# Scores of a pair of heads as two 64-column matmuls, forget row in two halves, own panels turned by transposes

## The chip, the cores and the metric

One Trainium2 chip, all 8 cores, each running the same program on 64 of the 512 tokens as its own, without communication between cores. The time is that of the slowest core in device microseconds (us), from launch to end; a profiled execution also gives each core's span from the first to the last instruction.

## The reference

One decoder layer on x of 512 x 2048 in float32: `h = rms_norm(x) * (1 + scale) + shift`, with shift, scale and gate from `silu(c) @ w_ada`; `proj = h @ w_in`, split into three groups of heads; their outputs, each times `silu(z)`, are joined and multiplied by `w_out`; the result is normed, gated and added to x.

```python
# short convolution, width 3, 4 tiles of 128 columns
y_a = gate_b * sum(conv_w[j] * shifted(gate_c * u, j))
# forgetting attention, 6 heads
cum = cumsum(log_sigmoid(f_logit + b_f))
sc  = q @ k.T * scale + cum[q] - cum[k];  causal softmax;  @ v
# native sparse attention, 6 query heads on 2 key/value heads: three softmaxes
#   compressed keys (31), selected blocks (with 512 tokens all 8 blocks are taken), window
sc  = q @ k.T * scale + t5_bias;  softmax;  @ v;   out = g0*o_cmp + g1*o_sel + g2*o_win
```

`cum[q]` is the same for all keys of a row and falls out of the softmax, so the kernel adds only `-cum[k]`.

## The kernel before

**Tiles.** A core computes the keys and values of all 512 tokens (they are needed by its own queries) and queries, gates and z of its own 64 tokens. Queries are paired: two heads of 64 tokens fill 128 partitions, so a score tile is 128 x 512. There are 12 jobs (`JOBS`): for each of three pairs of sparse-attention heads a selected, a window and a compressed score, and then three pairs of forgetting-attention heads. Pair 1 of the sparse heads has one head on each key/value head.

**The weight stream.** All weights come in an order written out by `load_order` (303 loads, mostly 512 KB), through `w_raw`, a ring of 11 slots; SyncE issues a load when the unit that held its slot has been used (`unit_used` from PE, `ada_used` from VectorE). "ada" loads are consumed by VectorE (L1144). The others are units of PE. Units of kind first, early, tile, panel and the own panels U and GC are split: ScalarE rounds to fp32r (`w_hi`, L908), VectorE or in the first part GpSimd takes the rest (`w_lo`, L1090, L1404), and PE makes three fp32r products (L587 to L589). The other own panels (L722), cmp (L733) and out (L743) run in plain fp32 with 64 stationary columns, two matmuls at a time on the two partition halves of one bank.

**Order.** `plan_tasks` hangs further work behind numbered units, and every engine walks the same list: own panel j is staged by ScalarE (`own_stage`, L1016), turned by PE three units later (`own_turn`, L747) into the PSUM bank `TURNED`, taken by VectorE (`own_turn`, L1210), then passed through silu (`silu_exp` on ScalarE, `silu` and `silu_end` on VectorE). The own panels of plain fp32 hold even steps of the contraction on partitions 0 to 63 and odd ones on 64 to 127; the turning product with `stack` (two identities, one under the other) adds the two halves. PE must see `turned` of the previous use before it writes the bank `TURNED` again. A job is: `score` on PE (L793), `bias` (maximum, on VectorE), `exp` on ScalarE, `weigh` on VectorE, `turn` on PE (four transposes, L823), `turn_out` on ScalarE, later `mix` on PE.

**Scores.** Pairs 0 and 2 of the sparse heads take one matmul with both heads' queries stationary (L819). Pair 1 takes two matmuls into the same 128 rows, each with 128 stationary columns of which the other head's 64 are zero (`qn_apart`, L816, L817); the forgetting heads do the same from `qf_apart` (L809), and a third fp32 matmul adds the forget row: `head_rows` (6 x 128, -1 at the head of each row) by `cum_T` (6 x 512, L810). `cum_T` is a ScalarE copy of what the task `cum` (L784) leaves in `TURNED`; one unit ("out") lies between that task and the first forget score (L793), which waits for it. `qn_apart` is cleared by GpSimd as its first instruction, `qf_apart` by VectorE after the last convolution tap, since its memory holds `u_T`, `conv_y` and `w2` before.

Of the kernel before, what the change touches and what calls it, by code (L numbers as in the profile page):

```python
# [24 lines left out]
F32 = mybir.dt.float32  # L25
F32R = mybir.dt.float32r
# [326 lines left out]
def layer_program(nc, x, x_own, own_cols, columns, b_forget, w2_k, w2_v, rel_bias, stream, consts, causal_in, onehot, out):  # L353
    ctx = ExitStack()
    with ctx:
# [11 lines left out]
        def row(names, offset):  # L367
            made = []
            for name, shape, dt in names:
# [21 lines left out]
            [("kf", [P, HF - KF_EARLY, S], F32), ("cum_T", [HF, S], F32), ("head_rows", [HF, PAIRS, P], F32),  # L391
# [13 lines left out]
        (yT, prob_T, prob, conv_z), o_s = row(  # L405
            [("yT", [P, KT, OWN], F32), ("prob_T", [P, 2 * S + P], F32), ("prob", [P, 2, S], F32),
             ("conv_z", [P, CT, OWN], F32)], o_mid)
        o = max(o_c, o_s, o_x)
        (qn, qn_apart, qf_apart, zs, ze, staged, bias_t, kf_early, ks, kw), o = row(
            [("qn", [P, HN, OWN], F32), ("qn_apart", [P, 2, P], F32), ("qf_apart", [P, HF, P], F32),  # L410
# [5 lines left out]
        (u_T, conv_y), o_conv = row([("u_T", [P, CT, HALO], F32), ("conv_y", [P, CT, HALO], F32)],  # L416
                                    end_of["qf_apart"] - 4 * HF * P)
        assert o_conv <= end_of["qf_apart"]
        w2 = at("w2", [P, 2, 2, HD], F32, end_of["qf_apart"] - 4 * HF * P)
# [25 lines left out]
        def sem(name):  # L445
# [15 lines left out]
        tile_done, own_staged, z_exp, panel_act, hid_staged, hid_exp, p_exp, f_exp, f_ln, y_sqd, y_std = (  # L461
            sem(n) for n in ("tile_done", "own_staged", "z_exp", "panel_act", "hid_staged", "hid_exp", "p_exp",
                             "f_exp", "f_ln", "y_sqd", "y_std"))
# [10 lines left out]
        apart_zero, pool_lo, h_ready, turned = (  # L474
            sem(n) for n in ("apart_zero", "pool_lo", "h_ready", "turned"))
# [109 lines left out]
        def _(pe):  # L585
# [161 lines left out]
            def own_turn(j, use):  # L747

                pe.wait_ge(own_staged, j + 1)
                c0 = GATES if j == GATE_PANEL else 0  # L750
                for t in range(len(OWN_PANELS[j][2])):
                    src = staged[:, j % 2, c0 + t * P:c0 + (t + 1) * P]
                    if j in (U_PANEL, GC_PANEL):
                        mm = pe.transpose(TURNED[:, t * HALO:(t + 1) * HALO], src[0:HALO, :], ident[0:HALO, 0:HALO])
                    else:
                        mm = pe.matmul(TURNED[:, t * OWN:(t + 1) * OWN], src, stack[:, 0:OWN], start=True, stop=True)  # L756
                if j == GATE_PANEL:
                    mm = pe.matmul(TURNED[:, 2 * OWN:2 * OWN + GATES], stack, staged[:, j % 2, 0:GATES],
                                   start=True, stop=True)
                mm.then_inc(turn_mm, 1)  # L760
# [140 lines left out]
        def _(act):  # L901
# [101 lines left out]
            for w in range(N_FIRST, NW):  # L1003
                for ahead in ISSUE[w]:
                    hi_half(ahead)
                for name, i in TASKS[w]:
# [38 lines left out]
                    elif name == "cum":  # L1045
                        turned_copy(TURN[name, i], cum_T[:, :], TURNED[0:HF, :])
# [31 lines left out]
        def _(dve):  # L1078
# [131 lines left out]
            def own_turn(j):  # L1210

                at_tile = lambda t, n: TURNED[:, t * OWN:(t + n) * OWN]
# [5 lines left out]
                elif j == GB_PANEL:  # L1218
                    ins = dve.tensor_tensor(conv_z[:, :, :].rearrange("p m q -> p (m q)"), at_tile(0, CT),
                                            conv_z[:, :, :].rearrange("p m q -> p (m q)"), ALU.mult)  # L1220
                else:
                    if j == GATE_PANEL:
                        dve.tensor_copy(gate[:, :], TURNED[:, 2 * OWN:2 * OWN + GATES])
# [4 lines left out]
                    for t, (kind, i) in enumerate(OWN_PANELS[j][2]):  # L1228
                        if kind == "z":
                            continue  # L1230
                        if kind == "qn":
                            if i // 2 == 1:
                                ins = dve.tensor_scalar(qn_apart[:, i % 2, i % 2 * OWN:(i % 2 + 1) * OWN], at_tile(t, 1),
                                                        SCALE, None, ALU.mult)
                            else:
                                ins = dve.tensor_scalar(qn[:, i, :], at_tile(t, 1), SCALE, None, ALU.mult)
                        else:
                            ins = dve.tensor_scalar(qf_apart[:, i, i % 2 * OWN:(i % 2 + 1) * OWN], at_tile(t, 1),
                                                    SCALE, None, ALU.mult)
# [6 lines left out]
            def conv_tap(tap):  # L1246
# [10 lines left out]
                if tap == CW - 1:  # L1257

                    fence(dve.memset(qf_apart[:, :, :], 0.0))
# [57 lines left out]
            for w in range(N_FIRST, NW):  # L1317
# [4 lines left out]
                for name, i in TASKS[w]:  # L1322
# [28 lines left out]
                    elif name == "logf":  # L1351
# [16 lines left out]
                        dve.tensor_tensor(fl[:, :, :], fl[:, :, :], fe[:, :, :], ALU.subtract).then_inc(logf_done, 1)  # L1368
                    elif name == "conv_y":
                        dve.wait_ge(silu_done, SILUS.index(ZA_PANEL) + 1)  # L1370
                        dve.tensor_tensor(yT[:, 0:CT, :], conv_z[:, :, :], zs[:, 0:CT, :], ALU.mult).then_inc(y_ready, 1)
# [24 lines left out]
        def _(pool):  # L1396
            pool.memset(qn_apart[:, :, :], 0.0).then_inc(apart_zero, 1)
# [134 lines left out]
```

## Time and profile before

| | |
|---|---|
| three runs | 525.29, 525.74, 529.18 us; median 525.74 |
| profiled execution | 522.57 us, slowest core's span 520.7 |
| spans of the 8 cores | 516.0 to 520.7 us |
| PE busy | 479.1 us, 92% of the span |
| PE weight loads | 321.7 us, 62% |
| VectorE busy | 289.3 us, 56% |
| ScalarE busy | 161.9 us, 31% |
| weights and inputs moved | 151.33 MB, mean 291 GB/s |
| granted TensorE clock | 0.984 on the slowest core |

The three runs scatter by 3.9 us; the profiled execution is 3.2 us under their median. A busy share is an average over stages with different limits, so the stage in which an instruction lies says more than its engine's share. The names PE, DVE, ACT, POOL and SP stand for TensorE, VectorE, ScalarE, GpSimd and SyncE. A plain fp32 matmul is recorded as two instructions, an fp32r one and a transpose as one. Own panels are turned at 226, 254, 283, 303 (the gate panel), 325 and 350 (U and GC), 373, 397, 416, 436 and 450 us; the scores of pair 1 stand at 341, 356 and 368 us, the forget scores at 457, 471 and 495 us.

### The profile page before, as it was taken

The numbers are of one execution on the slowest core, as the hardware profiler recorded it, in microseconds if no ns is written. First come the engines' busy times: TensorE is split into PE (matmuls) and PEld (weight loads), VectorE is DVE, ScalarE is ACT, GpSimd is POOL, SyncE is SP. The second block draws the span as 40 slices with busy tenths as digits, with TensorE's granted clock in tenths as the row PEclk, the third lists the DMA queues.
The fourth block names the chain that finished last, engine by engine and source line by source line (L and its number), as shares of the span: only waits on it lengthen the run. The fifth ranks groups of instructions, "written<-read, shape, count | busy, mean of one in ns | idle before, by whom it ended". The sixth has DMA issues, their size and how long they took to land.

```text
span 520.7 us, 6121 instructions; the slowest of 8 cores (516.0 to 520.7 us)
## 1 busy us (share of the span) xinstructions
PE 479.1 (92%) x2324; PEld 321.7 (62%) x2324; DVE 289.3 (56%) x474; ACT 161.9 (31%) x265; POOL 104.7 (20%) x53
## 2 busy tenths in 40 slices
PE   4666998999977999999999999999999999999995
PEld 1445876776765875566657667664566677646641
DVE  3899798879898151232225699856365242442112
ACT  3833424452434410030113265421112211231112
POOL 0055766767855700000000000000000000000000
PEclk9979999999999899999999999999999999999998
DMA  7999999989999777999996999979999979978891
GB/s 224 327 342 337 313 282 306 290 274 323 313 321 305 243 216 246 323 342 320 334 292 191 313 338 328 323 253 297 318 312 283 318 269 316 305 261 283 284 309 51
DMA packets 47031, 151.33 MB, mean 291 GB/s; under 512 B 5477, under 2 KB 6261, under 8 KB 46492
## 3 DMA queue, kind: packets, MB, share of 16 engines
q1 hardware_dynamic: 46780, 150.68, 89.7%
q8 instruction: 18, 0.29, 0.2%
q10 hardware_dynamic: 192, 0.27, 0.1%
q14 instruction: 9, 0.07, 0.0%
q0 software_dynamic: 32, 0.01, 0.0%
HBM read 150.39 MB, written 0.55 MB: 290 GB/s over the span
## 4 chain that ended last, share of the span: by engine, by line
PE 66%; DMA 14%; DVE 10%; issue 5%; ACT 3%; POOL 1%; SPq 1%; DVEq 0%; ACTq 0%
PE bank L722 12%; PE bank L587 12%; DMA w_raw<-stream 12%; PE bank L589 10%; PE bank L588 10%; DVE w_raw L1144 6%; PE bank L743 6%; PE bank L733 3%; DMA x_sb<-x 3%; DVE w_lo L1090 2%; PE bank L859 1%; PE bank L756 1%; PE bank L632 1%; PE bank L635 1%; PE bank L809 1%
## 5 line engine op out<-in xcount | busy, mean ns | idle before, releaser
L908 ACT ACTIVATE w_hi<-w_raw 128x512 fp32r<-128x512 f32 (+6 forms) x91 | 72.9, 803 | 179.4 <-DMA w_raw<-stream 160.8
L1090 DVE TENSOR_TENSOR w_lo<-w_raw,w_hi 128x512 fp32r<-128x512 f32 (+2 forms) x60 | 51.8, 869 | 78.5 <-ACT w_hi L908 78.3
L1404 POOL TENSOR_TENSOR w_lo<-w_raw,w_hi 128x896 fp32r<-128x896 f32 (+5 forms) x31 | 74.7, 2411 | 54.8 <-ACT w_hi L908 54.8
L587 PE MATMUL bank<-w_hi,h_hi 128*128 128x512 f32 (+1 forms) x192 | 72.6, 378 | 0.0
L588 PE MATMUL bank<-w_lo,h_hi 128*128 128x512 f32 (+1 forms) x192 | 68.2, 355 | 0.0
L589 PE MATMUL bank<-w_hi,h_lo 128*128 128x512 f32 (+1 forms) x192 | 68.1, 355 | 0.0
L722 PE MATMUL bank<-w_raw,xo_mix 128*64 128x512 f32 (+2 forms) x288 | 65.8, 561 | 0.0
L587 PEld LDWEIGHTS bank<-w_hi,h_hi 128*128 128x128 f32 x192 | 36.0, 188 | 24.7 <-issue 16.6
L587 PE MATMUL bank<-h_hi,w_hi 128*128 128x512 f32 x112 | 45.0, 402 | 6.4 <-POOL w_lo L1404 2.5
L632 PE MATMUL bank<-h_hi,w_hi 128*128 128x512 f32 x112 | 31.7, 426 | 14.1 <-ACT h_hi L961 14.1
L589 PE MATMUL bank<-h_hi,w_lo 128*128 128x512 f32 x112 | 43.8, 391 | 0.0
L588 PE MATMUL bank<-h_lo,w_hi 128*128 128x512 f32 x112 | 43.6, 390 | 0.0
L1144 DVE CUSTOM_DVE_ANT_0 w_raw<-w_raw,c_bc,b 128x1024 f32<-128x1024 f32 x16 | 32.7, 2044 | 14.7 <-DMA w_raw<-stream 14.7
L589 PEld LDWEIGHTS bank<-w_hi,h_lo 128*128 128x128 f32 x192 | 36.1, 188 | 5.5
L588 PEld LDWEIGHTS bank<-w_lo,h_hi 128*128 128x128 f32 x192 | 36.1, 188 | 4.7 <-issue 0.5
L632 PEld LDWEIGHTS bank<-h_hi,w_hi 128*128 128x128 f32 x112 | 22.0, 202 | 20.8 <-ACT h_hi L961 12.3
L1144 DVE CUSTOM_DVE_ANT_0 w_raw<-w_raw,c_bc,cols 128x1024 f32<-128x1024 f32 x16 | 32.9, 2055 | 0.2
L1409 POOL TENSOR_TENSOR h_lo<-x_mix,h_hi 128x512 fp32r<-128x512 f32 x16 | 29.7, 1859 | 10.9 <-ACT x_mix L965 10.9
L587 PEld LDWEIGHTS bank<-h_hi,w_hi 128*128 128x128 f32 x112 | 21.0, 188 | 17.2 <-issue 5.2
L635 PE MATMUL bank<-h_hi,w_lo 128*128 128x512 f32 x112 | 30.9, 419 | 0.0
L722 PEld LDWEIGHTS bank<-w_raw,xo_mix 128*64 128x64 f32 x288 | 17.1, 136 | 21.5 <-issue 17.5
L743 PE MATMUL bank<-w_raw,yT 128*64 128x512 f32 x128 | 30.1, 601 | 0.1
(199 smaller groups left out, 623.9 us busy)
## 6 DMA issues: line engine op xcount, KB each, us to landing
w_raw<-stream SPq DMA_DIRECT2D x225, 512.0 KB, 7.4
w_raw<-stream SPq DMA_DIRECT2D x34, 256.0 KB, 5.6
w_raw<-stream SPq DMA_DIRECT2D x18, 448.0 KB, 6.5
x_sb<-x SPq DMA_DIRECT2D x4, 1024.0 KB, 11.9
w_raw<-stream SPq DMA_DIRECT2D x7, 320.0 KB, 6.7
w_raw<-stream SPq DMA_DIRECT2D x8, 274.0 KB, 4.9
w_raw<-stream SPq DMA_DIRECT2D x8, 262.0 KB, 5.3
w_raw<-stream SPq DMA_DIRECT2D x2, 384.0 KB, 7.9
```

What stands on the lines that cost most here:

```text
L587: pe.matmul(dst, a_hi, b_hi, start=first, stop=False)
L588: pe.matmul(dst, a_hi, b_lo, start=False, stop=False)
L589: return pe.matmul(dst, a_lo, b_hi, start=False, stop=last)
L632: pe.matmul(bank[m][:, :], hi[:, cs[m]], h_hi[:, k, :], start=k == 0, stop=False)
L635: pe.matmul(bank[m][:, :], lo[:, cs[m]], h_hi[:, k, :], start=False, stop=False)
L722: mm = pe.matmul(dst[rows, 0:n], xo_mix[:, k, 0:OWN], raw(w)[:, ws], start=k < 2, stop=k >= KT - 2)
L743: mm = pe.matmul(bank[half][n * OWN:(n + 1) * OWN, :], yT[:, m, :], raw(w)[:, n * S:(n + 1) * S], start=i == 0, stop=i == KT - 1)
L908: act.activation(split(w)[0], raw(w), ACT.Copy).then_inc(hi_done, 1)
L1090: dve.tensor_tensor(lo, raw(w), hi.bitcast(F32), ALU.subtract).then_inc(lo_done, 1)
L1144: dve.tensor_tensor_reduce(src, src, c_bc[:, half * HALF:(half + 1) * HALF], scale, mid[:, i:i + 1] if half else bias, ALU.mult, ALU.add, ...
L1404: pool.tensor_tensor(lo, raw(w), hi.bitcast(F32), ALU.subtract).then_inc(pool_lo, 1)
L1409: pool.tensor_tensor(h_lo[:, k, :], x_mix[:, k % 2, :], h_hi[:, k, :].bitcast(F32), ALU.subtract).then_inc(h_ready, 1)
```

## The change

`qn_apart` and `qf_apart` go. The queries of the forgetting heads are held as `qf` (6 heads of 64 tokens). For pair 1 and for the forgetting heads each head's score is a matmul of 64 stationary columns into its own partition half of the score bank. The forget row is held in two fp32r parts: ScalarE rounds `TURNED` into `cum_T[:, 0]`, VectorE subtracts that from `TURNED` into `cum_T[:, 1]`, and two fp32r matmuls of 128 columns add them. The own panels but U and GC are turned by plain transposes of 128 x 128, so that the two halves stand side by side in `TURNED`, and VectorE adds them: a copy or a scaled copy of the first half, a fence (a wait for its own result), and an addition of the second. For GB it is three operations through `zs`. The two memsets go; `conv_z` now lies in the first tiles of `yT`, and `u_T`, `conv_y`, `qf` and `w2` share other addresses.

```diff
 (kf, cum_T, head_rows, causal), o2 = row(
-    [("kf", [P, HF - KF_EARLY, S], F32), ("cum_T", [HF, S], F32), ("head_rows", [HF, PAIRS, P], F32),
+    [("kf", [P, HF - KF_EARLY, S], F32), ("cum_T", [HF, 2, S], F32R), ("head_rows", [HF, PAIRS, P], F32R),
...
-        (yT, prob_T, prob, conv_z), o_s = row(
+        (yT, prob_T, prob), o_s = row(
...
+        conv_z = yT[:, 0:CT, :]
...
+        qf = at("qf", [P, HF, OWN], F32, o)
...
 # PE, own_turn
-    mm = pe.matmul(TURNED[:, t * OWN:(t + 1) * OWN], src, stack[:, 0:OWN], start=True, stop=True)
+    mm = pe.transpose(TURNED[:, t * P:(t + 1) * P], src, ident)
...
 # PE, score
-                    pe.wait_ge(apart_zero, 1)
...
     for half in range(2):
         h = 2 * p + half
-        pe.matmul(SCORE[:, :], qf_apart[:, h, :], keys_f(h), start=(half == 0), stop=False)
-    mm = pe.matmul(SCORE[:, :], head_rows[:, p, :], cum_T[:, :], start=False, stop=True)
+        pe.matmul(SCORE[half * OWN:(half + 1) * OWN, :], qf[:, h, :], keys_f(h), start=True, stop=False)
+    pe.matmul(SCORE[:, :], head_rows[:, p, :], cum_T[:, 0, :], start=False, stop=False)
+    mm = pe.matmul(SCORE[:, :], head_rows[:, p, :], cum_T[:, 1, :], start=False, stop=True)
...
     if p == 1:
-        pe.matmul(SCORE[:, 0:n], qn_apart[:, 0, :], keys[0], start=True, stop=False)
-        mm = pe.matmul(SCORE[:, 0:n], qn_apart[:, 1, :], keys[1], start=False, stop=True)
+        for half in range(2):
+            mm = pe.matmul(SCORE[half * OWN:(half + 1) * OWN, 0:n], qn[:, 2 * p + half, :], keys[half],
+                           start=True, stop=True)
...
 # ScalarE, task cum
-    turned_copy(TURN[name, i], cum_T[:, :], TURNED[0:HF, :])
+    act.wait_ge(turn_mm, TURN[name, i] + 1)
+    act.activation(cum_T[:, 0, :], TURNED[0:HF, :], ACT.Copy).then_inc(cum_hi, 1)
...
 # VectorE, task cum
+    dve.wait_ge(cum_hi, 1)
+    dve.tensor_tensor(cum_T[:, 1, :], TURNED[0:HF, :], cum_T[:, 0, :].bitcast(F32),
+                      ALU.subtract).then_inc(turned, 1)
...
 # VectorE, own_turn
+    def halves(t, n):
+        both = TURNED[:, t * P:(t + n) * P].rearrange("p (m a q) -> p m a q", a=2, q=OWN)
+        return both[:, :, 0, :], both[:, :, 1, :]
...
 # GB
-    ins = dve.tensor_tensor(conv_z[...], at_tile(0, CT), conv_z[...], ALU.mult)
+    fence(dve.tensor_copy(zs[:, 0:CT, :], halves(0, CT)[0]))
+    fence(dve.tensor_tensor(zs[:, 0:CT, :], halves(0, CT)[1], zs[:, 0:CT, :], ALU.add))
+    ins = dve.tensor_tensor(conv_z, zs[:, 0:CT, :], conv_z, ALU.mult)
...
 # z tiles
-    ins = dve.tensor_copy(zs[:, m0:m0 + n, :].rearrange("p m q -> p (m q)"), at_tile(0, n))
+    fence(dve.tensor_copy(zs[:, m0:m0 + n, :], halves(0, n)[0]))
+    ins = dve.tensor_tensor(zs[:, m0:m0 + n, :], halves(0, n)[1], zs[:, m0:m0 + n, :], ALU.add)
...
 # q tiles
-    one tensor_scalar(..., at_tile(t, 1), SCALE, None, ALU.mult) per tile, into qn, qn_apart or qf_apart
+    fence(dve.tensor_scalar(dst, first_half, SCALE, None, ALU.mult))
+    ins = dve.scalar_tensor_tensor(out=dst, in0=second_half, scalar=SCALE, in1=dst,
+                                   op0=ALU.mult, op1=ALU.add)
...
-    fence(dve.memset(qf_apart[:, :, :], 0.0))
...
-            pool.memset(qn_apart[:, :, :], 0.0).then_inc(apart_zero, 1)
```

## Rows read from the trace of the kernel before

**Rows 1.** The page: share of the chain that ended last, by engine.
```profile
PE 66%; DMA 14%; DVE 10%; issue 5%; ACT 3%; POOL 1%; SPq 1%; DVEq 0%; ACTq 0%
```

**Rows 2.** Busy time by window: us busy and (x)instructions per engine, PEclk, DMA share, GB/s.
```profile
230.00:260.00 30.00, 30.00 (x151) 18.06 (x151) 9.05 (x19) 3.83 (x7) 0.00 (x0) 1.00 1.00 328
...
450.00:460.00 10.00, 10.00 (x50) 4.27 (x50) 3.05 (x6) 2.92 (x3) 0.00 (x0) 1.00 0.99 330
...
470.00:500.00 30.00, 29.64 (x135) 17.34 (x133) 5.30 (x13) 4.33 (x9) 0.00 (x0) 1.00 0.86 273
```

**Rows 3.** Waits of PE after 190 us: us in total, times, longest.
```profile
PE bank L587 <- issue: 1.8, 1, 1.8
...
PE bank L830 <- DVE u_T L1214: 1.0, 1, 1.0
```

**Rows 4.** Chain of waits, panel turns and pair 1's scores: start us, us, what.
```profile
226.29 0.84 PE bank L756 x8
...
283.43 1.03 PE bank L756 x8
...
289.09 0.59 PE bank L775 x4
...
353.96 0.59 PE bank L830 x4
...
355.56 1.06 PE bank L816 x2
...
356.62 0.86 PE bank L817 x2
...
357.47 1.01 PE bank L722 x4
```

**Rows 5.** Chain of waits around the first forgetting-attention score.
```profile
450.64 2.73 PE bank L743 x12
...
456.65 1.91 PE bank L809 x4
...
458.57 1.05 PE bank L810 x2
...
460.63 0.43 PE bank L587
```

**Rows 6.** ScalarE in order of time: start us, us, line, operation [idle before].
```profile
298.67 1.06 ACT L908 ACTIVATE w_hi<-w_raw 128x1024 fp32r<-128x1024 f32 x1 [1.85 <-DMA w_raw<-stream]
...
455.68 0.59 ACT L994 ACTIVATE cum_T<-bank 6x512 f32<-6x512 f32 x1 [3.42 <-PE bank L789]
```

**Rows 7.** VectorE in order of time, the third own panel's turn and what follows.
```profile
284.50 0.35 DVE L1233 TENSOR_SCALAR qn_apart<-bank 128x64 f32<-128x64 f32 x2 [0.42 <-PE bank L756]
...
288.25 0.43 DVE L1345 TENSOR_TENSOR hid<-h_raw,hid 128x256 f32<-128x256 f32 x1
```

**Rows 8.** VectorE groups by line and form: count, busy us, mean ns, idle before.
```profile
L1159 DVE TENSOR_TENSOR kf_early<-bank,kf_early 128x512 f32<-128x512 f32 x8 | 5.5, 685 | 6.8 <-PE bank L589 6.8
...
L1227 DVE COPY zs<-bank 128x256 f32<-128x256 f32 x3 | 1.3, 424 | 10.0 <-PE bank L756 10.0
...
L1227 DVE COPY zs<-bank 128x128 f32<-128x128 f32 x2 | 0.6, 285 | 3.8 <-PE bank L756 3.8
```

**Rows 9.** Window and chain at the one later dip of the clock.
```profile
168.00:173.00 5.00, 4.75 (x14) 3.77 (x15) 0.00 (x0) 3.77 (x7) 5.00 (x4) 0.66 1.00 378
...
168.25 2.68 PE bank L632 x7
...
173.31 1.59 PE bank L638 x7
```

**Rows 10.** The weight stream's loads after 440 us: issue times, and time to landing.
```profile
L546 SPq DMA_DIRECT2D w_raw<-stream x33: 327/328/638, 441.6 to 501.9; - x33
...
DMA to landing us min/median/max: 4.8/6.8/9.9
```

**Rows 11.** The end of the chain of waits: the last eight units.
```profile
507.05 7.04 PE bank L743 x32
```

More of the change, by code:

```diff
@@ L404, in layer_program @@
                                     ("hid", [P, CMP_HID], F32)], o_mid)
-        (yT, prob_T, prob, conv_z), o_s = row(
-            [("yT", [P, KT, OWN], F32), ("prob_T", [P, 2 * S + P], F32), ("prob", [P, 2, S], F32),
-             ("conv_z", [P, CT, OWN], F32)], o_mid)
+        (yT, prob_T, prob), o_s = row(
+            [("yT", [P, KT, OWN], F32), ("prob_T", [P, 2 * S + P], F32), ("prob", [P, 2, S], F32)], o_mid)
+        conv_z = yT[:, 0:CT, :]
         o = max(o_c, o_s, o_x)
-        (qn, qn_apart, qf_apart, zs, ze, staged, bias_t, kf_early, ks, kw), o = row(
-            [("qn", [P, HN, OWN], F32), ("qn_apart", [P, 2, P], F32), ("qf_apart", [P, HF, P], F32),
+        (u_T, conv_y), o_conv = row([("u_T", [P, CT, HALO], F32), ("conv_y", [P, CT, HALO], F32)], o)
+        qf = at("qf", [P, HF, OWN], F32, o)
+        w2 = at("w2", [P, 2, 2, HD], F32, o)
+        o = max(o_conv, -(-max(end_of["qf"], end_of["w2"]) // 32) * 32)
+        (qn, zs, ze, staged, bias_t, kf_early, ks, kw), o = row(
+            [("qn", [P, HN, OWN], F32),
              ("zs", [P, KT, OWN], F32), ("ze", [P, CT * OWN], F32), ("staged", [P, 2, S], F32),
@@ L415, in layer_program @@
                                            end_of["zs"] - 4 * KT * OWN)
[L416 to L419, printed above, removed]
         hot = at("hot", [BUCKETS + 1, DIST], F32, end_of["staged"] - 4 * 2 * S)
@@ L472, in layer_program @@
             sem(n) for n in ("y_ready", "mix_read", "y_gained", "y_scale", "fin_done"))
-        apart_zero, pool_lo, h_ready, turned = (
-            sem(n) for n in ("apart_zero", "pool_lo", "h_ready", "turned"))
+        pool_lo, h_ready, turned = (sem(n) for n in ("pool_lo", "h_ready", "turned"))
         block = ctx.enter_context(nc.Block())
@@ L755, in own_turn @@
                     else:
-                        mm = pe.matmul(TURNED[:, t * OWN:(t + 1) * OWN], src, stack[:, 0:OWN], start=True, stop=True)
+                        mm = pe.transpose(TURNED[:, t * P:(t + 1) * P], src, ident)
                 if j == GATE_PANEL:
-                    mm = pe.matmul(TURNED[:, 2 * OWN:2 * OWN + GATES], stack, staged[:, j % 2, 0:GATES],
+                    mm = pe.matmul(TURNED[:, 2 * P:2 * P + GATES], stack, staged[:, j % 2, 0:GATES],
                                    start=True, stop=True)
@@ L1221, in own_turn @@
                 else:
                     if j == GATE_PANEL:
-                        dve.tensor_copy(gate[:, :], TURNED[:, 2 * OWN:2 * OWN + GATES])
+                        dve.tensor_copy(gate[:, :], TURNED[:, 2 * P:2 * P + GATES])
                     if any(kind == "z" for kind, _ in OWN_PANELS[j][2]):
                         m0, n = z_tiles(j)
-                        ins = dve.tensor_copy(zs[:, m0:m0 + n, :].rearrange("p m q -> p (m q)"), at_tile(0, n))
[L1228 to L1239, printed above, removed]
@@ new lines, in own_turn @@
+                        fence(dve.tensor_copy(zs[:, m0:m0 + n, :], halves(0, n)[0]))
+                        ins = dve.tensor_tensor(zs[:, m0:m0 + n, :], halves(0, n)[1], zs[:, m0:m0 + n, :], ALU.add)
+                    qs = [(t, kind, i) for t, (kind, i) in enumerate(OWN_PANELS[j][2]) if kind != "z"]
+                    if qs:
+                        t, kind, i = qs[0]
+                        dst = (qn if kind == "qn" else qf)[:, i:i + len(qs), :]
+                        first_half, second_half = halves(t, len(qs))
+                        fence(dve.tensor_scalar(dst, first_half, SCALE, None, ALU.mult))
+                        ins = dve.scalar_tensor_tensor(out=dst, in0=second_half, scalar=SCALE, in1=dst,
+                                                       op0=ALU.mult, op1=ALU.add)
@@ L1256, in conv_tap @@
                 fence(ins)
-                if tap == CW - 1:
-                    fence(dve.memset(qf_apart[:, :, :], 0.0))
             def silu(j):
```

10 lines of the change are left out of this document (4 added, 6 removed).

## The prediction

> **What bounds the kernel now.** I read the page first, for the chain that ended last, then the windows, then PE's waits, then the chain piece by piece in the stretches that the diff touches.
>
> PE holds 66% of the chain and DMA 14% [rows 1]. The windows place this: the DMA part lies before 190 us, where x and the first weights come in and where no edit of this change does work that counts. From 190 us on PE is busy in every window, 30.00 of 30 us at 230 to 260 and 29.64 of 30 at 470 to 500, with the clock at 1.00 [rows 2]. Its waits after 190 us that bear on the change are two [rows 3]: 1.8 us at 298 us and 1.0 us at 327 us. So what an edit takes from PE after 328 us should reach the end in full. Between 300 and 328 us the chain runs over VectorE (the lo halves of the split weights), so there PE's savings are worth nothing and VectorE's extra work costs its full length.
>
> Behind the first wait stands ScalarE: its copy of the fourth own panel into `staged` is queued behind a `w_hi` rounding that itself waited 1.85 us for the weight stream [rows 6]. The second is `turn` waiting for VectorE's `u_T` copy [rows 3].
>
> **Panel turns.** Eleven own panels are turned. U and GC keep their transposes. Of the other nine, seven have four tiles, the gate panel and the last q panel two. A four-tile turn costs PE 1.03 us where it follows 64-column work, 0.84 us where it follows 128-column work [rows 4]: each fp32 matmul is two records (x8 for four). A transpose of a 128x128 fp32 tile is one record; four of them take 0.59 us, after 64-column work [rows 4]. Five turns follow 64-column work: 5 x 0.44 = 2.2 us. Two, at 226 and 254 us, follow 128-column work: the rows give 0.25 each, and the transposes should be a little shorter there too; I take 0.3 each, 0.6. The last panel has two tiles, half of a difference of 0.25: 0.1. The gate panel's turn lies in VectorE's stretch: 0. Sum 2.9.
>
> From this come two deductions. The turns at 226, 254 and 283 us (1.04 us together) stand ahead of the 1.8 us wait; that wait is set by a load, and loads are issued on PE's progress, but some of the stream's backlog there is bandwidth. I let 0.3 of it be absorbed (bounds 0 and 1.04). And VectorE's share of the third panel's turn grows: today four 64-column products, 0.35 us for a pair [rows 7], 0.6 for the four; then two passes of 256 columns with a fence between, 0.42 each [rows 8] plus the fence, 0.9. Behind it on VectorE stands `hid`, whose last product ends at 288.68 [rows 7], and PE takes it at 289.09 [rows 4]. Slack 0.4, added 0.3, and PE arrives no later than today relative to its own turn: 0.1 lost.
>
> The other turns also take a second pass on VectorE, 0.4 us [rows 8], and the GB panel three instead of one. Before the next use of the turned bank lie two or more units, each about a microsecond or longer, and VectorE is busy 9.05 of 30 us at 230 and 5.30 of 30 at 470 [rows 2]: nothing. The exception is the gate panel at 304 us, in VectorE's stretch: a second pass of 128 columns, 0.285 [rows 8], and a fence, 0.34 us on the chain. ScalarE's `silu_exp` waits for the later result; the roundings queued behind it are issued five units ahead, so 0.4 us is covered. The clearing of `qf_apart` (one memset on VectorE, at 357 us) and that of `qn_apart` (first instruction of POOL, which then waits for `vec`) go, both beside other work: 0. The new addresses and `conv_z` inside `yT` move no instruction: 0.
>
> **Scores of pair 1.** Before, selected and window scores are two 128-column fp32 matmuls, 0.86 us apiece, 1.06 for the first when it follows 64-column work [rows 4]. After, they are two 64-column matmuls on two partition halves. `unit` for "out" does just that: three such pairs take 2.73 us [rows 5], so 0.86 a pair, plus 0.15 where the form changes. The window score stands between 64-column panels: 1.06 + 0.86 + 1.01 (the panel pair behind, which pays the change) become 0.86 + 0.86, saving 1.2. The selected score stands between 128-column work: 1.72 becomes 1.01, and the next fp32r matmul takes 0.43 instead of 0.23 (seven in a row take 1.59 us) [rows 5, 9]: 0.5 saved. The compressed one has 31 columns: 0.1. Sum 1.8.
>
> The change of form is where a page speaks against the change. The row shows 0.15 us for going to 64 columns and 0.2 for coming back. The Trainium skill, TensorEngine Tiling (Array Packing), Key Properties, says that changing the tiling mode drains TensorE. The trace agrees. Two such changes are new, both at the selected score; without them the sum would be 0.35 better, and I keep them in.
>
> **Scores of the three forgetting-attention pairs.** Before: 1.91 for the two head products and 1.05 for the forget row, 2.96 [rows 5]. After: the head pair follows an "out" unit in the same form, 0.86. The forget row becomes two fp32r matmuls of 128x512, but over 6 rows, which no row shows. Below, they cost what any fp32r matmul of 512 columns does, 0.43 and 0.23 [rows 5, 9]; above, half of the fp32 one each, 1.05 in all. I take the lower end, 0.66, since the cost follows columns in the fp32 case (1.05 with 6 rows against 1.06 with 128). Then 1.52, saving 1.44, for three 4.3 us (at the upper end 3.1). All three lie after 456 us, where PE bounds.
>
> **The new wait.** `cum` is now a ScalarE copy and behind it a VectorE subtraction. Today the copy runs 455.68 to 456.27 [rows 6], PE runs one "out" unit meanwhile and starts the score at 456.65 [rows 5], 0.4 after. The subtraction reads 512 columns of PSUM, 0.685 as the nearest row of that kind [rows 8]; VectorE has nothing queued ahead of it then. It ends near 457.1: PE stands still for 0.5 us (bounds 0.3 and 0.8). Everything on PE is behind it, nothing else is late for it, and the weights run ahead. It happens once.
>
> **Sum.** 2.9 - 0.3 - 0.1 + 1.8 + 4.3 - 0.5 - 0.34 = 7.8 us off. The profiled execution took 522.6 us (span 520.7), so its like would be 514.8. It lies 3.2 below the median of the three runs, 525.7; against that median the forecast is **517.9 us**. Bounds of the unknowns: 6.0 off (forget row at the upper end, longer wait, early turns swallowed) to 9.3 off (nothing absorbed, VectorE's pass fitting into its gaps), so 516.4 to 519.7; executions themselves spread by some 1.5 us more either way.
>
> **Rivals.**
> *The weight stream takes it back.* The DMA share is 0.99 to 1.00 in some windows, 328 and 330 GB/s [rows 2], and a faster PE cannot be fed faster there. Suppose that nothing is gained at the turns of 226, 254, 373 and 416 us, at the selected score and at the first forget score (less its wait), all of which lie in busy stretches of the stream: 0.6 + 0.9 + 0.5 + 0.9 = 2.9 goes, 4.9 off: 520.8. Against it: after 470 us the share is 0.86 [rows 2], loads land at most 9.9 us after issue, the last one is issued at 501.9 [rows 10], so it is there by 511.8, and PE comes to it after 513, as the last of eight units from 507.05 to 514.09 [rows 11]. The ring of eleven slots covers a microsecond here and there. Chance 0.14.
>
> *The halves don't run beside each other, or the forget row costs more,* so that the change does not do what it says. Then each pair costs 1.72: five pairs lose 0.86, 4.3 of the 7.8, leaving 3.5 off: 522.2. Against it: 32 "out" units in this form. Chance 0.07.
>
> *The clock falls.* Matmuls are replaced by transposes; if PE then looked idle, TensorE would go from 2.4 to 1.2 GHz after a turn. What that costs is to be seen once: at 168 us, after PE had waited for `h_hi`, the granted clock is 0.66 over 5 us, and seven matmuls take 2.68 us that take 1.59 at full clock [rows 9]. A third of 5 us is 1.7 us of full-speed work. At all nine changed turns it would be 15.3 us against 7.8 gained: 7.5 slower, 533.2. From the fifth such turn on the change loses. Against it: the nine groups of four transposes of `prob` leave the clock at 1.00 in every window after 190 us. The Trainium skill, TensorE: Matmul & The Clock Gate, Part 4, says that transposes don't count as PE work in the way matmuls do. That is the reason to keep it as a case; the trace does not bear it out for groups as short as these. Chance 0.04.
>
> **Numbers.** Forecast 0.68; stream 0.14; halves 0.07; clock 0.04; 0.07 for more gain than forecast, down to 515, as PE's waits move. The range 514.5 to 522.5 takes in the bounds, the spread and the first two rivals. A measurement tells about 1%, 5.3 us, from no change. Faster by more: forecast, more gain, and part of the stream's case: 0.79. Within 1%: the rest of it and the halves: 0.16. Slower: the clock and mishaps of that size, 0.05.
>
> **What would show it.** Right: transposes in groups of four at about 0.59 us; the head pair at 0.86 to 1.01; the forget row near 0.66; PE idle 0.5 us ahead of the first such score, released by VectorE's subtraction; PE free of waits for the stream after 328 us. Wrong: new waits of PE for `w_lo` or the stream after 330 us (the stream), pairs of 1.7 us (the halves), a granted clock under 1.00 between 190 and 500 us (the clock), or the first wait growing beyond 2.5 us.

## The result, and the profile after

The changed kernel takes **0.9882 of the time before, 95% interval 0.9846 to 0.9918**: of 525.7 us that is 6.2 us less (4.3 to 8.1). Two further comparisons, made beside the experiments, gave 0.9859 (0.9819 to 0.9898) and 0.985 (0.9806 to 0.9894), so 7.4 and 7.9 us less. The ratios leave disturbed executions out; the medians over all executions, 520.81 and 528.15 us, do not, and are not used here. The forecast was 517.9 us against 525.7, from 514.5 to 522.5; in the same terms the measurement is 519.5 (525.7 less 6.2), inside the range and 1.6 us slower than forecast. The profiled execution took 520.37 us, where its like had been forecast at 514.8.

The page after, of its slowest core, core 1: the span, busy times, chain by engine, clock by slice, and the weight queue.

```profile
span 518.3 us, 6059 instructions; the slowest of 8 cores (508.9 to 518.3 us)
...
PE 474.6 (92%) x2292; PEld 317.9 (61%) x2292; DVE 289.0 (56%) x477; ACT 163.0 (31%) x265; POOL 101.7 (20%) x52
...
PEclk9988989999999899999999999999979999999999
...
q1 hardware_dynamic: 46780, 150.68, 93.3%
...
PE 60%; DMA 17%; DVE 13%; issue 6%; ACT 3%; SPq 1%; DVEq 0%; ACTq 0%
```

PE is still the largest part of the chain, 60% where it had 66% [rows 1]. The span fell by only 2.4 us, less than the steps below give. Two things on core 1 hide the rest: its first stage, and the 7 in the clock's 30th slice.

Spans and clocks of the cores, after.

```profile
core 0: 514.4 us, clock 0.989
core 1: 518.3 us, clock 0.978
...
die 0 (median of its cores): 513.8 us, clock 0.981
die 1 (median of its cores): 513.8 us, clock 0.981
```

Against 519.0 and 517.8 for the dies before, the medians fell by 5.2 and 4.0 us. To see where, I read from the semaphore events of each trace when PE finished each numbered unit, and took the median over the cores: unit 30 ends the first stage (about 190 us), unit 206 is the last.

```
us between two units' ends, median of 8 cores (own reading of the traces)
             30-93  93-99 99-113 119-120 125-131 131-138 138-144 144-153 153-164 164-176 176-183 183-190 190-195 30-206
before       97.21  11.90  29.54   4.47   12.21   13.02   15.89   14.62   20.14   21.80   17.26   21.87    9.30  321.55
after        96.02  11.37  29.87   4.00   11.00   13.07   15.88   14.17   19.62   21.17   16.51   20.38    7.85  313.92
after_again  96.02  11.84  29.88   4.00   11.00   12.77   15.87   14.17   19.61   21.17   16.50   20.38    7.85  313.59
after_third  96.02  11.93  29.87   4.00   11.00   12.44   15.88   14.17   19.62   21.17   16.50   20.38    7.85  313.74
turns_only   96.03  11.71  29.87   4.47   12.21   12.57   15.88   14.16   19.62   21.17   17.25   21.87    9.30  318.95
scores_only  97.30  12.17  29.53   4.00   11.00   12.67   15.85   14.63   20.13   21.84   16.51   20.38    7.85  316.43
row_fp32     96.02  12.45  29.87   4.00   11.00   13.19   15.88   14.17   19.62   21.17   16.19   20.79    8.25  314.40
cum_early    96.01  12.04  29.86   4.00   11.00   12.84   15.85   14.17   19.59   23.60   13.49   20.38    7.85  313.53
lag_cum      96.02  12.04  29.86   4.00   11.00   12.21   15.88   14.17   19.59   23.60   13.61   20.38    7.85  313.22
stage_first  96.02  10.60  31.45   4.00   11.00   13.10   15.87   14.17   19.59   21.17   16.51   20.38    7.85  314.54
all_three    96.01  10.60  31.72   4.00   11.00   12.21   15.88   14.17   19.62   23.60   13.39   20.38    7.85  312.73
mix_twice    96.02  11.68  29.87   4.00   11.00   12.21   22.90   14.17   19.59   23.60   13.38   20.38    7.85  318.50
mix_split    96.02  12.07  29.88   4.00   11.00   12.20   15.88   14.17   19.62   23.60   13.47   20.38    7.85  312.47
split_again  96.02  11.67  29.88   4.00   11.00   12.21   15.87   14.17   19.62   23.60   13.53   20.38    7.85  312.32
```

In the columns: 30-93 holds the turns at 226, 254 and 283 us; 93-99 the wait at 298; 99-113 the gate panel's turn in VectorE's stretch; 119-120, 125-131 and 131-138 the selected, window and compressed score of pair 1, the last with the turn at 373; 138-144 pair 1's mix; 144-153, 153-164 and 164-176 the turns at 397, 416, and 436 and 450; 176-183, 183-190 and 190-195 the three forget scores. Stretches that no edit touches agree to 0.05 us between kernels and are left out (units 195 to 206: 12.26 in each). Medians of stretches add up to the last column only within some tenths, most of all where single cores stood.

Past 190 us the changed kernel is 7.6, 8.0 and 7.8 us shorter in its three traces. The first stage ends at 189.7 us before, and at 193.7, 190.1 and 190.2 in the three traces of after (medians; single cores of all kernels lie between 187.6 and 200). So the profiled execution of after began 4 us late, which its repeats did not.

The new work, core 0 after, the chain of waits (start us, us, what).

```profile
228.28 0.43 PE bank L755 x4
...
284.66 0.59 PE bank L755 x4
...
355.85 0.86 PE bank L816 x4
356.71 0.86 PE bank L721 x4
...
452.96 0.59 ACT cum_T L1047
...
453.58 0.69 DVE cum_T L1372
...
454.41 1.08 PE bank L807 x4
455.49 0.43 PE bank L808
455.91 0.23 PE bank L809
456.15 1.01 PE bank L742 x4
...
467.15 0.86 PE bank L807 x4
468.00 0.42 PE bank L808
468.43 0.23 PE bank L809
468.66 0.43 PE bank L586
```

A turn (L755) is four records of 0.43 us together behind 128-column work and 0.59 behind 64-column work, where it was 0.84 and 1.03 [rows 4]. The window score is 0.86 and the panel behind it no longer pays a change of form, 0.86 for 1.01 [rows 4]. A forget score is 0.86 for the head pair and 0.42 + 0.23 for the row, where it was 1.91 + 1.05 [rows 5]. Ahead of the first one, ScalarE's copy and VectorE's subtraction stand on the chain.

PE's waits after 190 us, core 1 after (line waited for: us in total, times, longest).

```profile
PE bank L830 <- DVE u_T L1219: 1.1, 1, 1.1
PE bank L827 <- DVE zs L1235: 0.9, 1, 0.9
...
PE bank L859 <- ACT prob_T L994: 0.5, 1, 0.5
...
PE bank L807 <- DVE cum_T L1372: 0.5, 1, 0.5
```

The same core before; no other core before waits for `zs`.

```profile
PE bank L827 <- DVE zs L1227: 0.3, 1, 0.3
```

The wait of L807 was forecast. That of L827, 0.9 against 0.3, was not: the forecast had put VectorE's second passes at nothing there. The wait of L807 is 0.5 us on seven cores; on core 7 it is 1.2, because there a late weight load stood ahead of the subtraction in VectorE's queue.

### The profile page after: what moved, and what is told of

Same layout as the page of the kernel before. It is cut to its first block, busy times and chain, and to the rows that moved or that the text cites. A ratio compares the mean times of both kernels' runs of the same rounds, so it can differ in the third digit from the quotient of the medians.

```text
span 518.3 us, 6059 instructions; the slowest of 8 cores (508.9 to 518.3 us)
## 1 busy us (share of the span) xinstructions
PE 474.6 (92%) x2292; PEld 317.9 (61%) x2292; DVE 289.0 (56%) x477; ACT 163.0 (31%) x265; POOL 101.7 (20%) x52
## 4 chain that ended last, share of the span: by engine, by line
PE 60%; DMA 17%; DVE 13%; issue 6%; ACT 3%; SPq 1%; DVEq 0%; ACTq 0%
DMA w_raw<-stream 14%; PE bank L586 11%; PE bank L721 11%; PE bank L588 10%; PE bank L587 10%; DVE w_raw L1145 8%; PE bank L742 5%; DMA x_sb<-x 3%; PE bank L732 3%; PE bank L859 2%; DVE w_lo L1091 2%; PE bank L850 1%; PE bank L830 1%; PE bank L631 1%; PE bank L634 1%
## 5 line engine op out<-in xcount | busy, mean ns | idle before, releaser
L1408 POOL TENSOR_TENSOR w_lo<-w_raw,w_hi 128x896 fp32r<-128x896 f32 (+5 forms) x31 | 71.9, 2322 | 61.7 <-ACT w_hi L908 61.7
L721 PE MATMUL bank<-w_raw,xo_mix 128*64 128x512 f32 (+2 forms) x288 | 67.1, 571 | 0.0
L588 PE MATMUL bank<-h_hi,w_lo 128*128 128x512 f32 x112 | 44.2, 394 | 0.0
L634 PE MATMUL bank<-h_hi,w_lo 128*128 128x512 f32 x112 | 29.4, 404 | 0.0
```

Source lines behind the costliest of these rows:

```text
L588: return pe.matmul(dst, a_lo, b_hi, start=False, stop=last)
L634: pe.matmul(bank[m][:, :], lo[:, cs[m]], h_hi[:, k, :], start=False, stop=False)
L721: mm = pe.matmul(dst[rows, 0:n], xo_mix[:, k, 0:OWN], raw(w)[:, ws], start=k < 2, stop=k >= KT - 2)
L1408: pool.tensor_tensor(lo, raw(w), hi.bitcast(F32), ALU.subtract).then_inc(pool_lo, 1)
```

## The experiments

**The changed kernel again, and the two parts of the change.** `turns_only` is the kernel before with this alone, and VectorE's two passes behind it:

```diff
-    mm = pe.matmul(TURNED[:, t * OWN:(t + 1) * OWN], src, stack[:, 0:OWN], start=True, stop=True)
+    mm = pe.transpose(TURNED[:, t * P:(t + 1) * P], src, ident)
```

`scores_only` is the changed kernel with the reverse of it and VectorE's one pass.

> The changed kernel once more, as the yardstick of this chip. Theory (the sum holds): from the end of the first stage (the last early unit, near 190 us) to the end of PE's last unit it is 8 us shorter than the kernel before, and the 4.0 us by which its first trace reached 190 us later is scatter of the first stage, so that this trace reaches it anywhere between 188 and 195 us. Rival (the first stage pays): the new addresses or the missing memset cost some 2 to 4 us before 190 us, each time, and this trace too gets there near 193 to 194 us.

> The kernel before with nothing but the new turning of the own panels (transposes on PE, two passes on VectorE); scores, forget row, memsets and addresses as before. The sum holds: 2.9 on PE, less 0.3 to 0.6 around 300 us and up to 0.9 at the new wait of the fifth turn of probabilities at 375 us: 1.2 to 2.5 us faster than before. Rival (turns are worth nothing, VectorE's second passes and new waits eat them): within 0.8 us of before. As the addresses are the old ones, the first stage should end where the kernel before ends it if the addresses matter.

> The changed kernel with the own panels turned as before (products with the stacked identity, one pass on VectorE); scores in halves, forget row in two fp32r parts, new addresses and no memsets, as changed. The sum holds: 1.8 + 4.3 - 0.5 = 5.6 us faster than before. Rival (the first stage pays for the new addresses): only 2 to 4 us faster, with the first stage ending 2 to 4 us later than in the run that changes the turns alone.

Measured: after_again 0.9859 (0.9819 to 0.9898), turns_only 0.9985 (0.9955 to 1.0016), scores_only 0.9892 (0.9857 to 0.9928). In the time the turns alone give 0.8 us (0.8 slower to 2.4 faster), which can't tell the forecast of 1.2 to 2.5 from its rival, less than 0.8; the scores alone give 5.7, for 5.6 forecast. Past 190 us turns_only is 2.6 us shorter than before. For scores_only that column says 5.1 with two cores of a mean granted clock of 0.93 in it, and 6.3 without them. Single cores of one run lie 3 to 5 us apart in this column, so the two parts of the change are better added up by stretches. The turns alone give 1.18 + 0.45 + 0.46 + 0.52 + 0.63 us less in 30-93 and 131 to 176 and 0.33 more in 99-113, 2.9 in all. The scores alone give 0.47 + 1.21 + 0.35 + 0.75 + 1.49 + 1.45 = 5.7 in 119-120, 125-138 and 176-195. The changed kernel has both sets, but for 131-138, where its new wait stands.

turns_only's profiled execution, at 526.89 us one of its longer ones, has spans from 513.1 to 525.0 us: on core 1, the slowest, PE's wait at 298 us was the longest, 3.1 us, and the clock fell at its end, from 303.4 to 310.2 us. Whether such waits are what keeps the ratio at 0.9985 is not shown.

PE's waits from 290 to 420 us, core 1 of turns_only.

```profile
PE bank L587 <- issue: 3.1, 1, 3.1
PE bank L830 <- DVE u_T L1218: 1.0, 1, 1.0
```

There is no wait of L827 for `zs` in it or on any other core of turns_only, though VectorE makes the same two passes. scores_only has one on two cores of eight, 0.3 and 0.7 us; the changed kernel on 7, 7 and 4 of eight in its three traces. So the wait becomes usual only with the second pass and a PE that is ahead as well.

**The forget row in one piece.** `row_fp32` is the changed kernel with `cum_T` and `head_rows` in fp32 and without VectorE's subtraction:

```diff
-    pe.matmul(SCORE[:, :], head_rows[:, p, :], cum_T[:, 0, :], start=False, stop=False)
-    mm = pe.matmul(SCORE[:, :], head_rows[:, p, :], cum_T[:, 1, :], start=False, stop=True)
+    mm = pe.matmul(SCORE[:, :], head_rows[:, p, :], cum_T[:, 0, :], start=False, stop=True)
```

> The changed kernel with the forget row as one plain fp32 matmul of 6 rows, copied by ScalarE alone, so without the new wait for VectorE. The sum holds: each of the three scores costs 1.05 instead of 0.66 on PE, 1.2 us more in all, and 0.5 less for the wait: 0.7 us slower than the changed kernel. Rival (6-row fp32r matmuls cost as much as the fp32 one): 0.5 us faster than the changed kernel.

Measured: 0.9869 (0.9836 to 0.9903), which the interval doesn't tell from the changed kernel's 0.9859; past 190 us 314.40 us against 313.59 to 313.92. Its chain on core 0, second forget score:

```profile
460.13 0.86 PE bank L807 x4
460.99 1.05 PE bank L808 x2
462.04 0.43 PE bank L586
```

1.05 us for the fp32 row against 0.42 + 0.23. The next fp32r product pays 0.43 in both, so the row in two parts saves 0.40 a job: 20.79 against 20.38 and 8.25 against 7.85. In 176-183 row_fp32 is 0.32 shorter, since it lacks the wait. The row's two parts are worth 1.2 us, less 0.7 for their wait.

**The wait for `cum`, one unit earlier.** `cum_early`:

```diff
-    at(max(PANEL_END[2], OWN_END[-1]) + 6, "cum")
+    at(max(PANEL_END[2], OWN_END[-1]) + 5, "cum")
```

> The changed kernel with the running sum of the forget logits one unit earlier, so that two units of a microsecond lie between it and the first forget score. Theory (the sum holds): PE's wait of 0.5 us for VectorE's subtraction goes and nothing takes its place: 0.5 us less between the end of the first stage and PE's last unit. Rival: the new wait only moves, since the earlier sum waits for the log of the gates or VectorE is behind: no gain.

Measured: 0.9851 (0.9814 to 0.9887). Moved across a boundary of the table, 164-176 and 176-183 are read together: 37.68 us after, 37.09 here. So 0.59 us less, for 0.5 forecast: the wait is gone on seven cores and 0.2 us on the eighth. The pair behind it stays long, 1.04 us on core 0 for 1.08 with the wait. In the whole time this can't be seen.

**The turn at 373 us, one unit earlier; the gate panel staged earlier.** `lag_cum` is cum_early and

```diff
-        at(OWN_END[j] + TURN_LAG, "own_turn", j)
+        lag = TURN_LAG - (j == 6)
+        at(OWN_END[j] + lag, "own_turn", j)
```

`stage_first` is the changed kernel in which ScalarE stages the gate panel ahead of rounding unit 101's weights, so that PE's wait at 298 us goes; `held` is the unit ahead of the last of that panel. `all_three` has all of these edits.

```diff
-                for ahead in ISSUE[w]:
-                    hi_half(ahead)
+                if w != held:
+                    for ahead in ISSUE[w]:
+                        hi_half(ahead)
+                if w == held + 1:
+                    act.wait_ge(unit_used, w + 1)
+                    act.activation(staged[:, GATE_PANEL % 2, 0:OWN_PANELS[GATE_PANEL][1]],
+                                   bank[O_BANK][:, 0:OWN_PANELS[GATE_PANEL][1]], ACT.Copy).then_inc(own_staged, 1)
+                    for ahead in ISSUE[held]:
+                        hi_half(ahead)
```

> The same, and own panel 6 turned one unit earlier, so that VectorE's two passes are over when PE wants to turn the fifth job's probabilities. Theory (the new wait at 375 us is VectorE being late): the waits of 0.6 to 0.9 us go, 1.1 to 1.4 us less in all between the end of the first stage and PE's last unit than in the changed kernel. As to the clock: if its dip near 380 us hangs on this wait of PE, no core shows one there now; if it comes from the products of 64 columns behind it (mix of pair 1), one or two cores of eight still do.

> The changed kernel, in which ScalarE copies the gate panel's product before it rounds the weights of the unit four further on, so that PE's wait near 298 us for that copy no longer hangs on a load. Theory: PE's wait of 0.7 to 2 us there goes, but VectorE bounds the stretch up to 328 us and keeps all but a few tenths: the wait for its copy of u_T near 327 us grows from 1.1 to 2 us or more, and the total gains 0 to 0.5 us. Rival: the stretch hangs on PE's start, and 1 us or more is gained. The clock dips seen near 300 us on one to two cores of eight should go, if they hang on this wait.

> All three edits together. Theory: 1.1 to 1.9 us less between the end of the first stage and PE's last unit than in the changed kernel, and a ratio to the kernel before of 0.981 to 0.985. Rival: the gains don't add up, and the ratio stays at that of the changed kernel, 0.986 to 0.988.

Measured: lag_cum 0.9839 (0.9811 to 0.9867), stage_first 0.9855 (0.9825 to 0.9886), all_three 0.984 (0.9812 to 0.9867). The times don't tell them apart, and past 190 us lag_cum is 0.4 to 0.7 us under the changed kernel and all_three 0.9 to 1.2, where 1.1 to 1.4 and 1.1 to 1.9 had been expected. The stretches tell more. 131-138 is 12.21 us in lag_cum and 13.07, 12.77 and 12.44 in the three traces of after: the wait for `zs` cost 0.86, 0.56 and 0.23 us in the median, and an earlier turn removes it. What held VectorE is in the chain of core 0 after.

```profile
362.46 8.39 DMA w_raw<-stream
...
370.88 0.64 ACT w_hi L908
...
371.54 0.69 DVE w_lo L1091
...
372.78 1.25 DVE w_raw L1145
...
374.04 0.35 DVE zs L1234
...
374.41 0.44 DVE zs L1235
...
374.89 0.30 PE bank L827
```

VectorE takes its work in order. A weight load landed late for it, ScalarE's rounding and VectorE's `w_lo` followed at once, then the end of `weigh`, a product for an "ada" load, then the two passes over the turned bank, and the transposes of `prob` (L827) wait for the second. By these rows PE would have come 0.44 us sooner with one pass. On core 1 the `w_lo` itself says how long VectorE stood:

```profile
371.92 0.69 DVE L1091 TENSOR_TENSOR w_lo<-w_raw,w_hi 128x512 fp32r<-128x512 f32 x1 [2.94 <-ACT w_hi L908]
```

stage_first loses at once what it gains: 93-99 falls by 0.8 to 1.3 and 99-113 grows by 1.6, so it is 0.6 to 1.0 us longer past 190 us, where a gain of 0 to 0.5 was expected. Its waits on core 1, 290 to 420 us:

```profile
PE bank L586 <- DVE w_lo L1101: 1.3, 2, 0.7
PE bank L830 <- DVE u_T L1229: 1.1, 1, 1.1
PE bank L827 <- DVE zs L1245: 1.0, 1, 1.0
```

The first line is new: PE comes earlier to weights whose `w_lo` VectorE has not made. The expected growth of the wait for `u_T` did not come: it stays at 1.1 us. From 300 to 328 us VectorE is the bound, and PE's time ahead of it is worth nothing.

**The clock at 384 us.** Core 1, the slowest after, lost time in 138-144: 19.7 us where the median core took 15.88. Its windows, and PE in order of time (us, us, line, operation, [idle before]):

```profile
380.00:410.00 30.00, 29.50 (x158) 19.24 (x157) 17.48 (x40) 7.58 (x16) 0.00 (x0) 0.89 0.88 273
384.00:388.00 4.00, 4.00 (x17) 3.15 (x18) 3.46 (x10) 0.82 (x2) 0.00 (x0) 0.50 0.88 314
...
380.70 2.00 PE L859 MATMUL bank<-prob_T,vals 128*128 128x64 f32 x16 [0.50 <-ACT prob_T L994]
...
382.98 3.56 PE L859 MATMUL bank<-prob_T,vals 128*128 128x64 f32 x16
...
387.09 3.34 PE L721 MATMUL bank<-w_raw,xo_mix 128*64 128x512 f32 x8
```

PE is busy throughout 384 to 388 us, and the granted clock is 0.50: of the two levels, 2.4 and 1.2 GHz, the lower. The sixteen records (eight fp32 products of 64 columns) of the second half of pair 1's mix take 3.56 us instead of 2.00, and eight records of panel matmuls 3.34 instead of 1.94. Before, the same core shows it too, from 383 to 386 us. Two theories: the waits ahead of it bring it, or these products do. `lag_cum` and `all_three` lack the wait for `zs`. `mix_twice` is lag_cum with the first half of that mix (18 records; its expectation below says 34) made three times over into the same bank; `mix_split` is lag_cum with the two halves of the mix two units apart:

```diff
 # mix_twice, on PE
+                        if i == 1:
+                            mix(i, (0,))
+                            mix(i, (0,))
 # mix_split, in the plan
-            at(w + MIX, "mix", p if kind == "cmp" else PAIRS + p)
+            late = 2 if (kind, p) == ("cmp", 1) else 0
+            if late:
+                at(w + MIX, "mix_a", p)
+            at(w + MIX + late, "mix", p if kind == "cmp" else PAIRS + p)
```

> The kernel with the earlier running sum and the earlier turn of panel 6, in which PE makes the first half of pair 1's mix (34 records of 64 columns) three times over, the first two results being overwritten. Theory (the dip of the clock near 380 us comes from the stretch of 64-column products, with waits or without): PE gets 2 x 2.3 = 4.6 us more of them, and instead of one core in eight most cores, five or more, show a dip between 375 and 395 us, each costing 1.7 us more for 3.4 us at half clock. Rival (the dip is chance, tied to nothing there): at most two cores show it, and the stretch grows by 4.6 us alone.

> The same base with the two halves of pair 1's mix two units apart, so that only 2.3 us of 64-column products stand in a row. Theory: no core shows the dip near 380 us, and the ratio to the kernel before is 0.981 to 0.984, since the slowest core no longer draws it. Rival: one or two cores show it all the same and the ratio stays at 0.984 or above.

> The kernel with the split mix once more, beside the changed kernel on the same chip. Theory: again no core with a dip near 380 us; 312.4 to 312.9 us from the end of the first stage to PE's last unit; a ratio to the kernel before lower than that of the changed kernel by 0.002 to 0.006 (1.4 us of waits, and the dip that the slowest core draws now and then). Rival: a core dips all the same, and the ratios are equal within 0.002.

> The changed kernel a third time, beside the split mix. The sum holds: 313.5 to 314 us from the end of the first stage to PE's last unit, a ratio of 0.985 to 0.988; its first stage ends within the 187 to 200 us seen so far, with no tendency.

Measured: mix_twice 1.0036 (0.9994 to 1.0078), mix_split 0.983 (0.9787 to 0.9874), split_again 0.9836 (0.9786 to 0.9886), after_third 0.985 (0.9806 to 0.9894). Cores whose clock was at 0.50 between 377 and 393 us, of 8:

```
before 1, after 2, after_again 1, after_third 1, turns_only 2, scores_only 0, row_fp32 0,
cum_early 0, lag_cum 1, stage_first 1, all_three 2      together 11 of 88
mix_twice 6 of 8        mix_split and split_again 0 of 16
```

mix_twice on core 0, three windows:

```profile
384.00:388.00 4.00, 4.00 (x30) 3.87 (x29) 3.86 (x8) 0.64 (x1) 0.00 (x0) 0.81 1.03 419
388.00:392.00 4.00, 4.00 (x18) 3.77 (x19) 1.48 (x5) 0.82 (x2) 0.00 (x0) 0.50 0.35 137
...
404.00:408.00 4.00, 4.00 (x24) 2.59 (x23) 1.29 (x2) 2.50 (x5) 0.00 (x0) 1.00 0.65 187
```

and mix_split on core 5:

```profile
381.53 2.00 PE L863 MATMUL bank<-prob_T,vals 128*128 128x64 f32 x16
...
385.68 2.00 PE L863 MATMUL bank<-prob_T,vals 128*128 128x64 f32 x16
```

In ten of the eleven falls of the upper rows the clock fell 4.6 to 4.8 us after the mix began, which is where it ends, and the slow work is the panel matmuls behind it. Only on core 1 after did it fall sooner, 2.4 us after the start, with PE's wait of 0.5 us for `prob_T` directly ahead. In mix_twice the falls come 5.4 to 9.3 us after the start, and at 3.0 on core 0, again behind such a wait, of 0.4 us. So a wait directly ahead may advance the fall; no run tests it.

More of these products bring the fall on six cores instead of about one, with PE at 4.00 of 4.00 us busy. So they can bring it on; the wait for `zs` is not needed, since the clock falls in lag_cum and all_three without it. That splitting them prevents it is not shown: at 11 in 88, sixteen cores without one come by chance 12 times in 100. The mean price is small: 1.7 us on a core where the fall lasts 3.4 us, but where it lasts longer that core can be the slowest, as core 1 was.

mix_split is 1.7 and 1.6% under the kernel before in its two comparisons and has the shortest times past 190 us. Next to it on one chip the changed kernel had 0.985 against 0.9836, a difference of 0.0014 where 0.002 to 0.006 was expected and under 0.002 was the rival; the intervals overlap, so the 1.4 us past 190 us (313.74 against 312.32) is read from traces alone.

## Why the prediction came out as it did

**Turns.** The three first ones gave 1.19 us (97.21 - 96.02) for a forecast 1.04: a turn behind 128-column work saved 0.41 where I had put 0.3. I had let 0.3 of it be absorbed by the wait at 298 us; 93-99 scatters between 11.37 and 12.45 in kernels that are the same up to there, so neither that nor its opposite can be seen. The 0.1 for `hid` is inside the 1.19. Those at 397 and 416 us gave 0.45 and 0.52 (0.44 each), those at 436 and 450 together 0.63 (0.54). The gate panel's second pass on VectorE cost 0.33 (0.34).

**Scores of pair 1.** Selected 0.47 (0.5), window 1.21 (1.2), both with their changes of form as rows 4 and 5 priced them. The compressed one is a mis-sized term: without the wait, 131-138 fell from 13.02 to 12.21, of which the turn is 0.45 (13.02 - 12.57), so it saved 0.36 where I had put 0.1 for 31 columns. PE on core 1, the panel ahead of this score and the split weights behind it, before:

```profile
363.83 1.08 PE L722 MATMUL bank<-w_raw,xo_mix 128*64 128x512 f32 x4
...
365.31 0.48 PE L587 MATMUL bank<-w_hi,h_hi 128*128 128x512 f32 x1
```

and after:

```profile
365.94 1.08 PE L721 MATMUL bank<-w_raw,xo_mix 128*64 128x512 f32 x4
...
367.04 0.50 PE L586 MATMUL bank<-w_hi,h_hi 128*128 128x512 f32 x1
```

1.48 us from one to the other became 1.10. The score follows a 64-column panel, so a change of form that the two 128-column matmuls paid and the halves don't fits the 0.26 more; I had counted columns alone. No run takes this apart.

**Forget scores.** 1.49 and 1.45 for the second and third (1.44). The first gave 0.75 with its wait, which cost 0.59 (0.5, bounds 0.3 to 0.8), and 1.34 without. The rest is its head pair, a mis-sized term: it takes 1.08 us, and 1.04 to 1.06 in cum_early without the wait, where I had put 0.86, which the second job's does take; why is open. The row costs 0.65 for 6 partitions, the lower end that I took, and 0.40 a job less than in fp32 (0.39); the head pairs save the remaining 1.05 to 1.09 of the second and third.

**The step that failed** is the cost of VectorE's second passes at the other turns, put at "nothing" because two or more units lie before the next use of the turned bank and VectorE is busy a third of the time or less. The count of units holds at 373 us: two lie between the panel's turn and the next user of the bank, `turn` of the compressed score. But they are worth 1.9 us of PE, and VectorE does not begin its passes when the turn ends. Its queue holds a `w_lo` that waits for the stream, the last steps of `weigh` and a product for an "ada" load, so that on core 0 the first pass begins at 374.04, 1.7 us after the turn has ended; I had judged VectorE free by its mean busy share. Median cost 0.86, 0.56 and 0.23 us. As neither half of the change brings the wait by itself on most cores, it also needs the 1.7 us by which the selected and window scores put PE ahead. That is the rival of the weight stream in its mechanism, though at one place of its six and for 0.2 to 0.9 us of its 2.9. The same holds, on single cores, for "VectorE has nothing queued ahead of it then" at the subtraction of `cum_T`: core 7 after waits 1.2 us and core 4 of stage_first 1.4, beyond the bound of 0.8.

**The sum** held in part by luck, through errors that cancel. More than forecast: the turns by 0.3 (1.19 + 0.45 + 0.45 + 0.52 + 0.63 = 3.2 for 2.9), the compressed score by 0.26, and perhaps the 0.3 of the absorption. Less: the wait for `zs` by 0.2 to 0.9 and the first forget score by 0.2. That leaves 7.6 to 8.0 past 190 us for 7.8 forecast. In the time, 6.2, 7.4 and 7.9.

**The rivals.** *Stream:* not borne out elsewhere; at 470 to 500 us PE is 29.64 of 30 us busy at a DMA share of 0.91, up from 0.86 [rows 2]. *Halves:* pairs take 0.86. *Clock after transposes:* not borne out; the only slice of the page's clock under 9 tenths past 190 us is the 30th, 376 to 389 us, and none of the falls in the traces of after stands at a changed turn. The Trainium skill, TensorE: Matmul & The Clock Gate, Part 4, says that transposes don't count as PE work in the same way; groups of four show nothing of it here, and what fell at 384 us stands behind matmuls of 64 moving columns. The drain at a change of tiling mode (the Trainium skill, TensorEngine Tiling (Array Packing), Key Properties) agrees with the 0.15 us more of the panel behind a forget score (1.01 for 0.86) and the 0.2 us more of the first fp32r product behind 64-column work (0.43 for 0.23).

**Open.** Only one trace of before gives its first stage, and the medians of that stage's end lie between 189.7 and 193.7 us over all kernels, so one or two microseconds lost or won there can't be excluded. The clock also falls near 300 us, on some cores: turns_only 2 cores, cum_early 2, after_again, row_fp32, scores_only, mix_twice one each. All eight are among the twenty cores of the fourteen traces whose wait at 298 was 1.87 us or more; of the other 92, the sixteen of stage_first and all_three without that wait among them, none fell there. One fall stands elsewhere, at 452 us on core 4 of stage_first, behind its wait of 1.44 us for `cum_T` (granted clock 0.57 from 452 to 456 us). All this fits a clock that falls at a wait of PE; no run lengthened a wait alone.

## What to carry to other kernels

Price a form of matmul by its neighbours as well: beside 64-column panels the window score saved 1.21 us, of which 0.86 is the halves and 0.35 the changes of form that went, and these show in the rows as the first instruction's surplus. When an edit adds a pass on another engine, look for the next user of the same bank in any task, and for what stands in that engine's queue between, not for its mean busy share: here a late load, the rounding and the `w_lo` behind it held back a copy that has nothing to do with that load. Read stretches between fixed units over all cores: they resolved 0.1 us where the interval of the slowest core's time was 4 us wide.

## What was not expected of the hardware

TensorE's clock fell to 0.50 while PE was recorded 100% busy, in most cases just as the fp32 products of 64 moving columns of pair 1's mix (36 records, 4.6 us) ended: about one core in eight as written, six of eight with the first half of them made three times. A row of 6 partitions in fp32r costs as much as one of 128, 0.42 and 0.23 us for 512 columns.
